# Strassen's seven products for ten of each layer's 22 up chunks, in a feed-forward of three passes

## The edit

The up chunks 2, 4, 6, ... 20 of each layer are no longer multiplied as two outputs over the whole width. Their weight chunk is laid out in four quarters of 512 columns (gate and val, even and odd channel tiles), and `seven_products` forms seven products of half size: 4 channel tiles x 3 matmuls each, of 256 columns (half of the tokens), 84 matmuls in all. Three of the seven take sums of weight quarters (`weight_sums` on VectorE, rounded by ScalarE, split by GpSimd), and four take sums of halves of the activations (`t_hi`, `t_lo`, formed once per layer). VectorE combines the seven results (`seven_glu`), then goes on as before, out of SBUF in place of PSUM. The uneven chunks and chunk 0 stay as they were (`plain`). The feed-forward goes in three passes of 6, 8 and 8 up chunks, so that `act_h` and `act_l` are shorter and the sums have room; a down chunk holds the weights of two outputs. The rotary tables, whose place the sums of activations take, are loaded again for the second layer. The diff, cut to its core:

```diff
 FT = 22
-HALVES = ((0, 12), (12, 10))
+PASSES = ((0, 6), (6, 8), (14, 8))
+HALF_TOK = TOK // 2
+QUARTER = KD // 2 * P
...
-        for h, (f0, nf) in enumerate(HALVES):
+        for h, (f0, nf) in enumerate(PASSES):
             for f in range(f0, f0 + nf):
-                take(("gate", l, f))
-                take(("val", l, f))
+                if f < 2 or f % 2:
+                    take_on(2 * (f == 0), ("gate", l, f))
+                    take_on(2 * (f == 0) + 1, ("val", l, f))
                 if f == 0:
                     take_on(4, ("ms", 2 * l + 1))
-            take(*[("down", l, h, t) for t in range(KD)])
+            for t in range(KD):
+                take_on((2, 3, 0, 1)[t % 4], ("down", l, h, t))
...
-        act_h = place("act_h", [P, 12, TOK], F32R, union)
-        act_l = place("act_l", [P, 12, TOK], F32R, union + 12 * TOK * 4)
+        act_h = place("act_h", [P, 8, TOK], F32R, union)
+        act_l = place("act_l", [P, 8, TOK], F32R, union + 8 * TOK * 4)
+        at_s = union + 16 * TOK * 4 + W_PHASE
+        sum_h = place("sum_h", [P, 3, QUARTER], F32R, at_s)
+        sum_l = place("sum_l", [P, 3, QUARTER], F32R, at_s + 12 * QUARTER)
+        sums = place("sums", [P, 3, QUARTER], F32, at_s + 24 * QUARTER)
+        y_pair = place("y_pair", [P, 4, HALF_TOK], F32, at_s)
+        t_sum = place("t_sum", [P, 4, HALF_TOK], F32, at_s + 16 * HALF_TOK)
...
 
             pool.wait_ge(S("one_row_set"), 1)
+            def split_seven(slot, chunk, use, shift):
+
+                pool.wait_ge(S("s_hi"), use(shift + 1))
+                nc.gpsimd.tensor_tensor(w_lo[:, slot, 0:UP_WIDTH], w_stage[:, slot, 0:UP_WIDTH], w_hi[:, slot, 0:UP_WIDTH].bitcast(F32),
+                                        ALU.subtract).then_inc(S("s_half"), 1)
+                pool.wait_ge(S("w_hi_done"), chunk(1))
+                nc.gpsimd.tensor_tensor(sum_l[:, :, :], sums[:, :, :], sum_h[:, :, :].bitcast(F32), ALU.subtract).then_inc(S("w_split"), 1)
+
...
@@ -1084,8 +1116,44 @@
                             pe.wait_ge(S("ya_inv"), l + 1)
                             spread(("ya_bc", l), rtok, 4)
 
+                def seven_products(f, i, c):
+
+                    n = seven(l, f)
+                    pe.wait_ge(S("s_half"), i + (n + 1))
+                    pe.wait_ge(S("normed"), i * 4 + 2 * (FT * l + f - 1))
+                    used[0] = True
+
+                    def product(out, wh, wl, xs):
+
+                        for j in range(KD // 2):
+                            w, (x_h, x_l) = slice(j * P, j * P + P), xs(j)
+                            mm(out, wl[:, w], x_h, j == 0, False)
+                            mm(out, wh[:, w], x_l, False, False)
+                            ins = mm(out, wh[:, w], x_h, False, j == KD // 2 - 1)
+                        ins.then_inc(S("s_done"), 1)
+
+                    def x_block(odd, half):
+                        cols = slice(half * HALF_TOK, (half + 1) * HALF_TOK)
+                        return lambda j: (xh[:, 2 * j + odd, cols], xl[:, 2 * j + odd, cols])
+
+                    def t_block(b):
+                        return lambda j: (t_hi[:, j, b, :], t_lo[:, j, b, :])
+
+                    def quarter(q):
+                        return w_hi[:, 0, q * QUARTER:(q + 1) * QUARTER], w_lo[:, 0, q * QUARTER:(q + 1) * QUARTER]
+
+                    left, right = slice(0, HALF_TOK), slice(HALF_TOK, TOK)
+                    product(s_bank[0][:, left], *quarter(0), x_block(0, 0))
+                    product(s_bank[1][:, left], *quarter(1), x_block(1, 0))
+                    product(o_bank[1][:, left], *quarter(2), t_block(3))
+                    product(s_bank[0][:, right], *quarter(3), t_block(0))
+                    pe.wait_ge(S("w_split"), i * 2 + (c + 1))
+                    product(o_bank[0][:, right], sum_h[:, 0, :], sum_l[:, 0, :], t_block(2))
+                    product(o_bank[0][:, left], sum_h[:, 1, :], sum_l[:, 1, :], t_block(1))
+                    product(s_bank[1][:, right], sum_h[:, 2, :], sum_l[:, 2, :], x_block(1, 1))
...
-                for h, (f0, nf) in enumerate(HALVES):
+                for h, (f0, nf) in enumerate(PASSES):
                     first = 0
                     if h == 0:
 
...
                         proj(("gate", l, 1), (c + 1) % 2, 0)
                         proj(("val", l, 1), (c + 1) % 2, 1)
+                        pe.wait_ge(S("t_split"), KD // 2 * (l + 1))
                     with pe.Fori(0, (nf - first) // 2) as i:
-                        for s in range(2):
-                            f = f0 + first + s
-                            begin_chunk(i * 2 + (c + first + s))
-                            proj(("gate", l, f), (c + first + s) % 2, 0, i, 1)
-                            proj(("val", l, f), (c + first + s) % 2, 1, i, 1)
+                        f = f0 + first
+                        seven_products(f, i, c + first)
+                        begin_chunk(i * 2 + (c + first + 1))
+                        proj(("gate", l, f + 1), 1, 0, i, 1)
+                        proj(("val", l, f + 1), 1, 1, i, 1)
                     c += nf
                     pe.wait_ge(S("act_split"), FT * l + f0 + nf - 2)
                     with pe.Fori(0, 2) as i:
-                        for s in range(4):
-                            begin_chunk(i * 4 + (c + s))
-                            o = acquire(("down", l, h, s), i, 1)
-                            for k in range(nf):
-                                if s == 0 and k >= nf - 2:
-                                    pe.wait_ge(S("act_split"), FT * l + f0 + k + 1)
-                                w = slice(k * P, k * P + P)
-                                r3(o[:, :], w_hi[:, (c + s) % 2, w], w_lo[:, (c + s) % 2, w], act_h[:, k, :], act_l[:, k, :],
-                                   k == 0, k == nf - 1, k == nf - 1)
-                    c += KD
+                        for s in range(2):
+                            begin_chunk(i * 2 + (c + s))
+                            o = [acquire(("down", l, h, 2 * s + t), i, 1) for t in range(2)]
+                            for ks in (range(nf - 2), range(nf - 2, nf)):
+                                for t in range(2):
+                                    for k in ks:
+                                        if s + t == 0 and k >= nf - 2:
+                                            pe.wait_ge(S("act_split"), FT * l + f0 + k + 1)
+                                        r3(o[t][:, :], wtile(w_hi, s, k, t), wtile(w_lo, s, k, t), act_h[:, k, :], act_l[:, k, :],
+                                           k == 0, k == nf - 1, k == nf - 1)
+                    c += KD // 2
 
 
         @block.scalar
...
 
+                def y_rows(j):
+
+                    pair = KD // 2 * l + j
+                    if pair:
+                        act.wait_ge(S("t_summed"), 3 * pair)
+                    for odd in range(2):
+                        k = 2 * j + odd
+                        A(y_pair[:, 2 * odd:2 * odd + 2, :], xt[:, k, :].rearrange("p (h c) -> p h c", h=2), ACT.Copy,
+                          scale=V(("g2", l), k)).then_inc(S("y_done"), 1)
+
+                def t_high(j):
+
+                    pair = KD // 2 * l + j
+                    act.wait_ge(S("t_summed"), 3 * pair + 3)
+                    A(t_hi[:, j, :, :], t_sum[:, :, :], ACT.Copy).then_inc(S("t_hi"), 1)
+
                 for k in range(KD):
...
                     if k in (1, 3, 5):
                         round_chunk(b2_chunk(l, 10 + k // 2), SLOT if k < 5 else UP_WIDTH)
+                    if k in (5, 7):
+                        t_high((k - 5) // 2)
+                    if k in (3, 5, 7):
+                        y_rows((k - 3) // 2)
                 round_chunk(b2_chunk(l, 13), UP_WIDTH)
-                evac(("ms", 2 * l + 1), tmp[:, 0, :], ACT.Sqrt, bias=V("eps6"))
-                round_chunk(b2_chunk(l, 14), UP_WIDTH)
+                t_high(2)
+                y_rows(3)
+                t_high(3)
+                evac(("ms", 2 * l + 1), rstd[:, :], ACT.Sqrt, bias=V("eps6"))
 
                 def round_weights(i, c, width):
 
...
+                def round_seven(i, c, n, part):
+
+                    if part == 0:
+                        act.wait_ge(S("summed"), i * 4 + (4 * n + 2))
+                        act.wait_ge(S("w_used"), i * 2 + (c - 1))
+                        A(w_hi[:, 0, 0:UP_WIDTH], w_stage[:, 0, 0:UP_WIDTH], ACT.Copy).then_inc(S("s_hi"), 1)
+                    else:
+                        act.wait_ge(S("summed"), i * 4 + (4 * n + 4))
+                        A(sum_h[:, :, :], sums[:, :, :], ACT.Copy).then_inc(S("w_hi_done"), 1)
+
                 c0 = b2_chunk(l, 12)
...
+                act.wait_ge(S("t_split"), KD // 2 * (l + 1))
+                round_seven(0, c0 + 2, seven(l, 2), 1)
+                for h, (f0, nf) in enumerate(PASSES):
...
+                    def seven_glu(i, first, then):
+
+                        f = f0 + first
```

(184 more changed lines are left out.)

98 lines of the change are left out of this document (47 added, 51 removed).

## The program it belongs to

```python
D_MODEL, SEQ, DEPTH, D_FF = 1024, 512, 2, 2816

def dwconv_centred(h, w, bias):
    hp = jnp.pad(h, ((0, 0), (1, 1), (0, 0)))
    return hp[:, :-2] * w[0] + hp[:, 1:-1] * w[1] + hp[:, 2:] * w[2] + bias

def second_block(...):
    for l in range(DEPTH):
        ...
        x = x + mix @ w_o[l]
        h = rmsnorm(x, norm2[l])
        up = dwconv_centred(h @ w_up[l], conv_w[l], conv_b[l])
        gate, val = up[..., :D_FF], up[..., D_FF:]
        x = x + (jax.nn.silu(gate) * val) @ w_down[l]
    return x
```

## Baseline

| what | before |
|---|---|
| median of 3 runs (lowest to highest) | 1680.38 us (1680.32 to 1680.81) |
| span of the profiled execution | 1679.2 us |
| PE (TensorE) busy | 1623.9 us, 97% |
| DVE (VectorE) busy | 802.3 us, 48% |
| ACT (ScalarE) busy | 698.6 us, 42% |
| POOL (GpSimd) busy | 683.0 us, 41% |
| feed-forward of the last layer: PE idle from 1310 to 1679 us, all waits | 0.8 us |
| mean granted TensorE clock | 0.992 of full |
| 128 x 2048 weight rounding on ACT (`w_hi`), feed-forward | 1.91 us |
| reciprocal of the norm, 128 x 512, on DVE | 3.35 us |

### Profiler output for the unedited kernel

The page is one execution under the profiler, slowest core; times in us unless marked ns, Lnnn a source line. Parts: engine busy times, 40 slices in busy tenths (PEclk is TensorE's granted clock), DMA queues, the critical chain, the costliest instruction groups (busy, mean ns, idle before and its releaser), DMA issues.

```text
span 1679.2 us, 23418 instructions
## 1 busy us (share of the span) xinstructions
PE 1623.9 (97%) x8698; PEld 1303.6 (78%) x8698; DVE 802.3 (48%) x1428; ACT 698.6 (42%) x1152; POOL 683.0 (41%) x514
## 2 busy tenths in 40 slices
PE   7999999899899999999999999999999999999999
PEld 6876678787667778778888888887877788888887
DVE  7427564403765367655554034425665555304540
ACT  4445552535545355544343133432554444213431
POOL 3533306442431433535443444445444543444433
PEclk9999999999999989999999999999999999999999
DMA  7322113222220322212222332134121232232222
GB/s 274 104 76 71 58 53 124 95 83 77 76 62 17 113 77 82 77 51 100 92 85 93 106 101 100 62 113 132 52 77 54 97 100 94 84 101 97 100 91 85
DMA packets 26878, 150.67 MB, mean 90 GB/s; under 512 B 3888, under 2 KB 4144, under 8 KB 12912
## 3 DMA queue, kind: packets, MB, share of 16 engines
q1 hardware_dynamic: 23968, 142.78, 25.1%
q10 hardware_dynamic: 2832, 6.84, 1.1%
HBM read 142.66 MB, written 2.10 MB: 86 GB/s over the span
## 4 chain that ended last, share of the span: by engine, by line
PE 67%; issue 19%; POOL 9%; DVE 3%; DMA 1%; ACT 1%; POOLq 0%; ACTq 0%; SPq 0%; DVEq 0%
PE ring L606 60%; POOL w_lo L586 9%; PE outs L678 2%; PE ring L658 1%; PE scores L658 1%; DMA xt<-in_x 1%; PE ring L687 1%; PE scores L687 1%; PE ring L701 1%; DVE probs_t L1642 0%; DVE mix_l L1860 0%; PE ring L735 0%; DVE xt L1812 0%; ACT w_hi L1148 0%; DVE row_sum L1683 0%
## 5 line engine op out<-in xcount | busy, mean ns | idle before, releaser
L586 POOL TENSOR_TENSOR w_lo<-w_stage,w_hi 128x258 fp32r<-128x258 f32 (+6 forms) x478 | 660.6, 1413 | 975.8 <-ACT w_hi L1148 575.8
L606 PE MATMUL ring<-xh,w_lo 128*128 128x512 f32 x1296 | 516.6, 399 | 25.2 <-DVE w_lo L1572 11.0
L606 PE MATMUL ring<-xl,w_hi 128*128 128x512 f32 x1296 | 510.2, 394 | 0.0
L606 PE MATMUL ring<-xh,w_hi 128*128 128x512 f32 x1296 | 507.2, 391 | 0.0
L606 PEld LDWEIGHTS ring<-xh,w_lo 128*128 128x128 f32 x1296 | 244.4, 189 | 91.4 <-issue 16.9
L606 PEld LDWEIGHTS ring<-xh,w_hi 128*128 128x128 f32 x1296 | 244.3, 188 | 54.7
L606 PEld LDWEIGHTS ring<-xl,w_hi 128*128 128x128 f32 x1296 | 244.9, 189 | 49.0 <-issue 0.5
L1503 ACT ACTIVATE w_hi<-w_stage 128x2048 fp32r<-128x2048 f32 (+2 forms) x70 | 116.6, 1666 | 154.8 <-PE ring L606 154.8
L1513 ACT ACTIVATE g<-ring,convw 128x512 f32<-128x512 f32 x88 | 68.2, 779 | 238.9 <-DVE ring L2017 238.9
L1148 ACT ACTIVATE w_hi<-w_stage 128x2064 fp32r<-128x2064 f32 (+2 forms) x85 | 127.5, 1514 | 73.8 <-PE ring L606 63.7
L1997 DVE TENSOR_TENSOR xt<-xt,ring 128x512 f32<-128x512 f32 x48 | 33.0, 688 | 233.2 <-PE ring L606 233.2
(11 more groups left out here) (292 smaller groups left out, 2166.7 us busy)
## 6 DMA issues: line engine op xcount, KB each, us to landing
w_stage<-in_mixed SPq DMA_DIRECT2D x62, 1032.0 KB, 4.8
w_stage<-in_up SPq DMA_DIRECT2D x44, 1024.0 KB, 4.8
w_stage<-in_down SPq DMA_DIRECT2D x16, 768.0 KB, 4.3
w_stage<-in_down SPq DMA_DIRECT2D x16, 640.0 KB, 3.8
xt<-in_x ACTq DMA_DIRECT2D x4, 512.0 KB, 11.6
g<-q SPq DMA_DIRECT2D x16, 128.0 KB, 2.4
out_t<-xt ACTq DMA_DIRECT2D x8, 256.0 KB, 2.0
mem_f<-in_mem SPq DMA_DIRECT2D x1, 1024.0 KB, 9.8
```

The costliest lines, as they stand in the source:

```text
L586: ins = nc.gpsimd.tensor_tensor(w_lo[:, slot, cols], source[:, cols], w_hi[:, slot, cols].bitcast(F32), ALU.subtract)
L606: ins = nc.tensor.matmul(o, lhs, rhs, start=start, stop=stop, skip_group_check=True)
```

## Timing with the edit

Slower: a run takes 9.6% more time than it did.

The changed kernel took 1842.89 us (median of 4 runs, 1836.60 to 1847.39), against 1680.60 us before: ratio 1.0961, 95% interval 1.0936 to 1.0986. It is slower by 162 us, where 1665 us had been forecast.

A forecast was written before the change was run, and what follows sets the result against it. TensorE was taken to bound the kernel where the change acts: 1680.4 us, less 28.5 us of TensorE's work, plus 13 us of new waits, gave 1665 us, range 1654 to 1676 us.

The forecast's parts named there:

- VectorE's 20.5 us for a pair: Up-chunk loop: VectorE needs an estimated 20.5 us for a plain plus a seven-product chunk, equal to TensorE's 20.5 us.
- The way to the other side: Every loop: VectorE's pair takes 22.5 us or more, VectorE sets the pace, about 1688 us; chance of slower 0.07.
- TensorE's gain: Twenty seven-product chunks: each takes 9.6 us on TensorE instead of 11.0 us, giving back about 28.5 us.
- The weight load per matmul: TensorE's matmuls in the up chunks: loading weights costs nothing at 256 columns either, with starts 0.114 us apart.
- The sum of the new waits: Whole feed-forward: about 7.5 us per layer, 15 us in all, less overlaps; 13 us entered the forecast.
- the last `act_l` of the three passes: End of each pass: down products wait for VectorE's last `act_l`, 2 us in the first pass, 1 us in the others.
- the weights of the first down chunk: End of each pass: weights rounded only after the last seven products are combined, then split by GpSimd; about 1 us per pass.
- the layer's start: Start of each layer: the last `x_lo` queues behind the sums of activations, about 2.5 us.

The follow-up runs named there:

- the fastest variant: Changed kernel with gate and val of seven-product chunks, and silu and product of every up chunk, in PSUM, GpSimd at full length: 1670.02 us, ratio 0.9936.

## Review

### Why the prediction was wrong

**The main cause.** The change puts both inputs of several VectorE operations in SBUF: of the product of silu(gate) and val in every up chunk, which had one in PSUM before, and in the seven-product chunks of one combination and of the norm products. With both inputs in SBUF they stand still while GpSimd subtracts to form the low parts of the weights. On average the product's 0.70 us became 2.86 us (44 cases), the 0.69 us of gate's norm product 3.12 us (20 cases), the 0.42 us of the combination 2.43 us (20 cases). In one pair of chunks the holds are 4.0 + 2.5 + 3.4 = 9.9 us, and the pair takes 30.9 us. A pair takes 21.6 to 21.9 us with the same instructions and these operands in PSUM, and VectorE's busy time falls from 1153 to 968 us. That run took 1670.0 us, the changed kernel 1842.9: this placement is worth 172.9 us, more than the whole loss of 162 us. The other side of the meeting shows it too: with the operands left in SBUF and GpSimd's subtractions cut short (an eighth of each weight chunk's low part, a quarter of the sums'), the kernel took 1672.7 us. That GpSimd is late with the low parts is not the cause, although 72.5 us of TensorE's waits are put down to it in the changed kernel: with the operands in PSUM GpSimd works as long (764 against 768 us), and 9.9 us of such waits are left.

The Trainium skill has this as a rule, on the page "SBUF — State Buffer", section "SBUF: two separate sides": VectorE and GpSimd share a pair of ports under an exclusive lock, which a VectorE operation with two SBUF inputs needs against a GpSimd operation that reads SBUF, and whoever comes second waits the whole instruction out. By that rule the traces agree: a held VectorE operation ends 0.28 us after GpSimd's where it has 256 columns and 0.55 us where it has 512, whatever was left of GpSimd's. Two norm products waited out two GpSimd operations in a row, 7.95 and 8.51 us.

**Why so many cases are hit.** 28 of the 44 products are held, and 42 of 44 when the kernel before is given the same product in SBUF. The meeting is no accident: GpSimd's subtraction starts when ScalarE's rounding ends. In a plain chunk ScalarE rounds the next weight chunk just ahead of the silu, and VectorE's product waits for that silu: GpSimd starts at 1604.44 us, the product at 1605.39 us. In a seven-product chunk VectorE's own second weight sum releases the rounding (1582.30 us), which releases GpSimd (1584.29 us), while VectorE goes on and comes to the combination at 1584.81 us.

**The step that failed: VectorE's 20.5 us for a pair.** The prediction took 7 us for a plain chunk and added 3.2 us for the combinations and 3 us for the weight sums, all by durations of operations that had one input in PSUM. It read the count and the sizes off the change, and not where the operands now lie. The count was nearly right: with the operands in PSUM the pair takes 21.6 to 21.9 us. The durations did not carry over, and the pair came to 30.9 us, above the 22 us that TensorE needed before.

**The way to the other side was named, and priced too low.** The prediction said that with 22.5 us per pair VectorE would set the pace, for 1688 us. The mechanism (VectorE sets the pace of every loop) is what happened: the chain of waits over a pair runs through VectorE and ScalarE. The size was off by 8 us per pair, because no cause was named for it.

**TensorE's gain was sized about right.** 28.5 us were forecast from 0.114 us per matmul of 256 columns. With the operands in PSUM they start 0.113 us apart in 13 of the 20 seven-product chunks and 0.118 us apart in 7, so a chunk takes 9.5 or 9.9 us in place of 11.0, and the twenty give about 27 us, an estimate from these spacings. The weight load per matmul stays nearly free, as said. With the holds away, 11.5 us of those 27 reach the end (1681.55 before in that comparison, 1670.02 after). The rest, some 15 us, goes to new waits and to some 7 us more spent at the lower clock; TensorE's idle time is 65.0 us in place of 55.3.

**The sum of the new waits.** Per layer the prediction listed 2, 1 and 1 us for the last `act_l` of the three passes, 1 us per pass for the weights of the first down chunk, and 2.5 us for the layer's start. That is 9.5 us and not its 7.5, so with the same 2 us off for overlaps its own terms give about 1669 us and not 1665. The size of the whole is roughly borne out by the 15 us above, the places are not: with the operands in PSUM no gap of over 0.5 us stands between a pass's up chunks and its down outputs, and the larger ones stand at the layers' starts and before some plain chunks. What each of them costs was not taken apart.

**The clock.** The mean granted clock fell from 0.992 to 0.956, which by 2 x 0.044 x 1838 is 162 us at 1.2 GHz in place of 27 us (that the loss is 162 us too is chance). The low stretches stand where TensorE has idle stretches: with the operands in PSUM it is 0.990. How much it adds to the loss is open, since in the loops TensorE was not the engine waited for. It is part of what the holds cost, not a second cause: the one change of operands brought both back.

**What stays open.** How the 172.9 us divide is known only in part: with only the silu and its product back in PSUM the kernel took 1775.8 us, so the product alone is worth 67 us, and the rest with it 106 us. By the traces, 135 of the 170 us between the two profiled executions lie in the up chunks and 34 in the down outputs, and the product alone brings back all of the 34.

### What to carry to other kernels

When a change moves an operand of VectorE from PSUM to SBUF, look whether the other input is in SBUF as well and what GpSimd runs at that moment; price the operation at GpSimd's remaining time, not at its own length. Do not trust the name in the list of waits: it pointed at GpSimd (72.5 us), and the held VectorE operations stood behind it. Keep one of the two inputs in PSUM where a bank is free: with banks 2 and 3 in use, a change that cost 162 us gained 0.6%. An engine at 48% busy is no reserve before its operations are priced under the new placement.

### What the runs showed of the hardware that was not expected

- A 256-column VectorE operation of 0.42 us took up to 4.46 us beside a GpSimd subtraction of 4.69 us. GpSimd, which had come first, was not slower for it: these subtractions take 4.69 us with the operands in PSUM as well.
- GpSimd is held too when it comes second. In four cases a tap with two SBUF inputs had started 0.25 us before GpSimd's subtraction; the tap kept its 0.75 us, and the subtraction took 5.04 to 5.06 us, where the median of its line is 4.61 us.
- The profile counts the held time as busy time of VectorE and the chain of waits calls it "issue" or VectorE's own. Of the growth from 802 to 1153 us some 185 us are held time, by the 968 us with the operands in PSUM; the rest is the new operations. No view names GpSimd as the releaser of a held operation; only the two timelines side by side do.
- The weight sums meet the same hold in the fastest variant: the first of the four is held in 14 of 20 cases and takes 1.40 us on average. At 1459.13 us it took 1.42 us, where GpSimd's subtraction ended at 1460.00 us, and 0.69 us is its own length.
- Matmuls of 256 columns started either 0.113 or 0.118 us apart at the full clock, one or the other for a whole stretch. With the operands in PSUM 13 of the 20 seven-product chunks had the first, with GpSimd's subtractions cut short all 20 had the second, and the kernel before has both (0.118 us at 27 us, 0.114 us at 634 us). The runs do not say why.
